# A gMLP stage with half of its row-block transposes moved from TensorE to DMA, and its TensorE order changed

**Profiler page.** The page is one execution under the profiler, slowest core; times in us unless marked ns, Lnnn a source line. Parts: engine busy times, 40 slices in busy tenths (PEclk is TensorE's granted clock), DMA queues, the critical chain, the costliest instruction groups (busy, mean ns, idle before and its releaser), DMA issues.

```text
span 2853.0 us, 50930 instructions; the slowest of 8 cores (2842.9 to 2853.0 us)
## 1 busy us (share of the span) xinstructions
PE 2785.3 (98%) x17343; PEld 1458.3 (51%) x17608; DVE 1822.0 (64%) x2536; ACT 1376.7 (48%) x2441; POOL 766.5 (27%) x1165
## 2 busy tenths in 40 slices
PE   6999999999999999999999999999999999999998
PEld 3566654444444444445666666664444444444443
DVE  2766767758568567584555555558576585675764
ACT  3444444436336355353566556666354353453542
POOL 3222334325234243240000000003232242232322
PEclk9999999999999999999999999999999999999999
DMA  8545596845435435275444544456202112022011
GB/s 159 158 130 141 150 160 131 153 106 90 119 73 98 118 45 126 85 213 139 107 106 107 130 123 108 106 167 223 81 1 75 42 33 75 15 60 75 1 60 45
DMA packets 286783, 294.74 MB, mean 103 GB/s; under 512 B 175936, under 2 KB 221248, under 8 KB 284224
## 3 DMA queue, kind: packets, MB, share of 16 engines
q1 hardware_dynamic: 223824, 223.05, 26.7%
q0 software_dynamic: 62560, 67.90, 14.8%
q10 hardware_dynamic: 144, 0.52, 0.1%
HBM read 198.37 MB, written 126.35 MB: 114 GB/s over the span
## 4 chain that ended last, share of the span: by engine, by line
PE 93%; DMA 2%; issue 2%; DVE 1%; ACT 1%; POOL 1%; DVEq 0%; POOLq 0%; SPq 0%; ACTq 0%
PE ps L787 41%; PE ps L804 21%; PE ps L1099 4%; PE ps L1114 4%; PE ps L1141 4%; PE ps L1128 4%; PE ps L354 3%; PE ps L343 3%; PE ps L378 3%; PE ps L1186 3%; PE ps L1163 2%; DMA big<-a_w_in 1%; PE ps L114 0%; PE ps L367 0%; DMA xf<-big 0%
## 5 line engine op out<-in xcount | busy, mean ns | idle before, releaser
L787 PE MATMUL ps<-big 128*128 128x512 bf16 x5517 | 1213.3, 379 | 11.6 <-DVE big L883 3.8
L787 PEld LDWEIGHTS ps<-big 128*128 128x128 bf16 x5632 | 550.9, 98 | 669.8 <-issue 6.6
L926 POOL TENSOR_TENSOR big<-big 128x512 bf16<-128x512 f32 x352 | 454.4, 1291 | 653.1 <-ACT big L839 643.7
L804 PE MATMUL ps<-big 128*128 128x512 bf16 x2760 | 607.4, 379 | 2.9
L830 ACT ACTIVATE big<-ps,big 128x512 f32<-128x512 f32 x704 | 542.3, 773 | 125.2 <-PE ps L787 124.7
L883 DVE SCALAR_TENSOR_TENSOR big<-ps,big 128x510 f32<-128x510 f32 x704 | 526.5, 748 | 79.6 <-DVE big L880 8.3
L880 DVE SCALAR_TENSOR_TENSOR big<-ps,big 128x511 f32<-128x511 f32 x704 | 525.0, 746 | 60.2 <-ACT big L830 12.2
L131 ACT ACTIVATE big<-big 128x1024 bf16<-128x1024 f32 x192 | 202.7, 1056 | 534.7 <-DVE big L891 251.0
L804 PEld LDWEIGHTS ps<-big 128*128 128x128 bf16 x2816 | 275.4, 98 | 332.4 <-issue 0.2
L139 POOL TENSOR_SCALAR big<-big 128x1 f32<-128x1 f32 x192 | 64.5, 336 | 1356.1 <-ACT big L131 1353.5
L891 DVE TENSOR_TENSOR big<-ps,big 128x1024 f32<-128x1024 f32 x64 | 78.4, 1224 | 446.9 <-PE ps L804 438.6
(11 more groups left out here) (80 smaller groups left out, 1846.1 us busy)
## 6 DMA issues: line engine op xcount, KB each, us to landing
hmid<-big SPq DMA_DIRECT2D x96, 512.0 KB, 2.8
big<-hmid SPq DMA_DIRECT2D x64, 512.0 KB, 4.0
big<-hin SPq DMA_DIRECT2D x32, 512.0 KB, 3.9
xf<-big SPq DMA_DIRECT2D x64, 256.0 KB, 2.3
big<-hmid SPq DMA_DIRECT2D x16, 1024.0 KB, 5.9
hout<-big SPq DMA_DIRECT2D x32, 512.0 KB, 2.7
big<-f_w_in POOLq DMA_DIRECT2D x22, 512.0 KB, 8.1
win<-f_w_in POOLq DMA_DIRECT2D x22, 512.0 KB, 5.6
```

The lines of the kernel that those rows point to most:

```text
L787: ins = e.matmul(c.bank(b + half), lhsT=W[:, k, c0:c0 + 128], rhs=self.hnT[t % 2][:, k, :], start=(k == 0), stop=(k == 7))
L804: ins = e.matmul(c.bank(u + half), lhsT=self.gated[:, k, b * 128:(b + 1) * 128], rhs=self.Wd[:, k, half * 512:(half + 1) * 512], start=(k ...
L926: e.tensor_tensor(out=self.gated[:, j, :], in0=self.accG[n % 3], in1=self.accU[n % 3], op=ALU.mult).then_inc(self.s_prod, 1)
```

**Starting point.**

| | before |
|---|---|
| median of 3 runs | 2853.24 us (2853.04 to 2855.35) |
| profiled execution | 2854.59 us |
| its span, slowest core | 2853.0 us |
| TensorE matmul, busy | 2785.3 us (98%) |
| VectorE, busy | 1822.0 us (64%) |
| ScalarE, busy | 1376.7 us (48%) |
| GpSimd, busy | 766.5 us (27%) |
| share of TensorE in the chain that ended last | 93% |
| TensorE busy, 200 to 300 us (gMLP) | 99.53 us of 100 |
| VectorE busy, 200 to 300 us | 68.49 us of 100 |

**Task.**

```python
def gmlp_mixer(h, w_in, v_norm_g, w_s, b_s, w_out):
    z = jax.nn.gelu(h @ w_in)
    u, v = jnp.split(z, 2, axis=-1)
    v = rmsnorm(v, v_norm_g)
    w = jnp.where(mask[None], w_s, 0)
    v = v.reshape(B, S // 128, 128, 8, 128)
    s = jnp.einsum('gij,bnjgc->bnigc', w, v) + b_s.T[None, None, :, :, None]
    out = u * s.reshape(B, S, 1024)
    return out @ w_out
...
h = h + gmlp_mixer(rmsnorm(h, a_norm_g[l]), ...)
```

**Patch.** In tiles 4 to 15 the even block's normalised rows are transposed by a DMA from SBUF to SBUF, issued by SyncE between two rows of stores; TensorE transposes the odd block alone, and VectorE copies that one alone. TensorE's order in a tile goes from U, S, U, S, V, O, V, T, O to S, U, S, U, V, O, V, O, T. VectorE's copy of the odd block's transposes moves behind vn, ahead of the last res. The semaphore counts are adapted.

```diff
@@
+        self.s_xT = c.sem("a_x_transposed")
...
+    def t_count(self, n):
+
+        return n + 1 if n < 8 else 8 + (n - 7) // 2
...
     def pe_tile(self, e, i):
+        self.pe_S(e, 2 * i)
         self.pe_U(e, i + 1, 0)
-        self.pe_S(e, 2 * i)
+        self.pe_S(e, 2 * i + 1)
         self.pe_U(e, i + 1, 1)
-        self.pe_S(e, 2 * i + 1)
         self.pe_V(e, 2 * i + 2)
         self.pe_O(e, 2 * i)
         self.pe_V(e, 2 * i + 3)
+        self.pe_O(e, 2 * i + 1)
         if i + 2 < NTILE:
             self.pe_T(e, i + 2)
-        self.pe_O(e, 2 * i + 1)
 
     def pe_T(self, e, i):
-        b = self.core.pe_take_unit(e, ("aT", i), ("hnT", self.s_hnT), 2 * i + 2)
+        b = self.core.pe_take_unit(e, ("aT", i), ("hnT", self.s_hnT), self.t_count(2 * i + 1))
...
-        for s in range(2):
+        for s in range(0 if i < 4 else 1, 2):
...
     def pe_U(self, e, i, part):
...
-        e.wait_ge(self.s_hnT, 2 * i + 2)
+        e.wait_ge(self.s_hnT, self.t_count(2 * i + 1))
+        if i >= 4:
+            e.wait_ge(self.s_xT, 16 * (i - 3))
...
     def act_sq_in(self, e, n):
...
-        if n >= 4:
-            e.wait_ge(self.s_T, n - 3 if n < 6 else n - 1)
+        if 4 <= n < 6:
+            e.wait_ge(self.s_T, n - 3)
+        elif 6 <= n < 10 or (n >= 10 and n % 2):
+            e.wait_ge(self.s_T, self.t_count(n - 2))
+        elif n >= 10:
+            e.wait_ge(self.s_xT, 16 * ((n - 10) // 2 + 1))
...
     def dve_tile(self, e, i):
...
         self.dve_vn(e, 2 * i + 2)
         if i + 2 < NTILE:
             self.dve_xn(e, 2 * i + 5)
-            self.dve_hnT(e, 2 * i + 4)
-            self.dve_hnT(e, 2 * i + 5)
         self.dve_xo(e, 2 * i)
         self.dve_vn(e, 2 * i + 3)
+        if i + 2 < NTILE:
+            self.dve_hnT(e, 2 * i + 5)
         self.dve_res(e, 2 * i + 1)
...
     def sp_tile(self, e, i):
         self.sp_row(e, 2 * i - 1)
+        if i + 2 < NTILE:
+            self.sp_xT(e, i + 2)
         self.sp_row(e, 2 * i)
+
+    def sp_xT(self, e, i):
+
+        e.wait_ge(self.s_V, 2 * i - 2)
+        e.wait_ge(self.s_xn, 2 * i + 1)
+        e.dma_start_transpose(out=self.hnT_rows(i)[:, :, 0:128], in_=self.xn_buf(2 * i)).then_inc(self.s_xT, 16)
```

More of the change, by code:

```diff
@@ L527, in dve_hnT @@
         i, s = n // 2, n % 2
-        e.wait_ge(self.s_T, n + 1)
+        e.wait_ge(self.s_T, self.t_count(n))
         e.tensor_copy(out=self.hnT_rows(i)[:, :, s * 128:(s + 1) * 128],
```

**Effect.** The edit cost 0.58% of the run time.

| | before | after |
|---|---|---|
| median | 2853.23 us (2853.04 to 2855.35, 4 runs) | 2869.36 us (2867.92 to 2872.03, 4 runs) |
| ratio to before | | 1.0058 (95%: 1.0046 to 1.0070) |
| span of the profiled execution | 2853.0 us | 2867.7 us |
| TensorE busy, whole span | 2785.3 us | 2795.4 us |
| TensorE waits, 80 to 410 us | 1.9 us (1.3 + 0.4 + 0.2) | 21.8 us (17.0 + 3.6 + 1.2) |

A forecast was written before the change was run, and what follows sets the result against it. TensorE was taken to bound the gMLP stage. Removed transposes save 6 to 7 us, but V's new 1.6 us stall for prod leaves each of 12 boundaries 1.05 us longer, +12.6 us net: 2865.5 us, range 2858.5 to 2870 us.

The forecast's parts named there:

- The sum: Whole kernel: 12 gMLP tile boundaries each 1.05 us later, +12.6 us with the transposes' gain counted, ending at 2865.5 us.
- The step from the last V's end to the next tile's first V: At each tile boundary: V starts 13.4 us after the last V's end, where before it took 12.35 us.
- The time at which TensorE would come to that V without a wait: At each tile boundary: the same work less half the transposes brings TensorE there after 11.8 us.
- The step that failed: At a tile's first V: its PSUM unit, now behind S, waits for the even block's prod, a new stall of 1.6 us.
- The chain through prod: VectorE's res to prod, through ScalarE, GpSimd and xo: 7.37 us with nothing to shorten, res from 5.9 us, prod ending at 13.3.
- 6 to 7 us, and near 2847 us if nothing else moved: TensorE in 12 tiles: 8 of 16 transposes gone save 0.5 to 0.6 us each; chance of over 0.2% faster 0.05.
- 12 boundaries: gMLP tile loop: the 1.05 us delay closes through V, O, V and is paid at each tile boundary, +12.6 us.
- The DMA transpose stays hidden: Even block's xn comes right behind prod, lands 6.1 us later; the U reading it begins more than 12 us later.

**Why the prediction was right in its sum and wrong in a step.**

**The main cause.** The new order puts the transposes of the next tile's rows nearly directly ahead of the work that needs them, the projection U. In each of 12 tiles TensorE's U waits 1.41 us by the profile, 1.57 us from start to start, for VectorE's copy of the transposed rows, which stands in VectorE's queue behind the last vn (the normalising of v); vn in turn waits for gelu, squares and root behind the last V (the projection to v). Against that stand 0.57 us a tile that the transposes moved to the DMA gave back. That makes a tile 1.0 us longer, 12.1 us in all. Another 3.5 us (1.15 and 2.39 us) are waits for PSUM units at the entry to the tile loop, made by putting S, the mixing over tokens, first: every kernel with S first has them, none without. With the transposes late but TensorE's old order of U and S, the kernel took 2871.5 us (ratio 1.0066); with the DMA transposes and the old order throughout it took 2855.2 us beside 2854.5 us of before. The late transposes are thus enough for the loss, but not the only thing that is: with S first and the transposes and their copy back in their old places the kernel still took 2867.5 us (1.0052).

**The sum held.** The forecast was 2865.5 us, with a tile 1.05 us longer; measured 2869.4 us, with a tile of 23.72 us in place of 22.71, so 1.01 us longer. The step from the last V's end to the next tile's first V was put at 13.4 us; it came to 345.07 - 331.70 = 13.37 us. The time at which TensorE would come to that V without a wait, put at 11.8 us, was right too: 13.37 less the 1.57 us stood still.

**The step that failed: where the stall is.** The prediction said that the first V, which now takes its PSUM unit from S, waits 1.6 us for prod (the product with u). V showed no wait; U did, 7.5 us earlier. The prediction traced PSUM units alone, and did not ask of each block moved who reads its result and how soon: the U behind the moved transposes reads their copy. By the rows of before it could have been counted: vn starts 4.04 us after the last V, takes 1.2 us and the copy 0.65 us, so the copy ends near 5.9 us, and TensorE comes to U at 4.4 us. That is a stall of 1.5 us where 1.57 was measured (1.41 in the bracket).

**Why the sum came out nevertheless.** It was luck that the two stalls are of one size. The chain through prod is real and ends almost at the same moment: in one tile of the changed kernel prod ended 0.14 us before V started, in the tile before it 0.40 us. It ended 13.23 and 12.95 us behind the last V, where the forecast had 13.3: vn began after 3.78 us and not 4.04, so res came after 5.58 us and not 5.9, and from res to the end of prod it took 7.65 and 7.37 us. With the copy moved ahead of vn U's wait fell to 0.60 us, and V then waited 0.78 us or more for prod; the kernel took 2873.3 us. With S first and the old place of the transposes V waited 0.2 us or more in every tile. The two stalls overlap and only the longer counts, so naming the wrong one cost nothing in the sum. But a repair aimed at it gains nothing: with S put back behind U and the transposes left last, V no longer waited for prod in the tiles and the kernel took 2871.5 us.

**"6 to 7 us, and near 2847 us if nothing else moved" failed too.** With the DMA transposes alone the kernel took as long as before (1.0006, 0.9995 to 1.0018). The row of 1.18 us for 16 transposes was read as TensorE's cost; eight cost 0.45 us in the rows after, 5.3 us for twelve tiles, and the rest of that row was a wait of some 0.12 us inside it and the modelled end. The premise that failed is that nothing on TensorE waits for another engine there: the transposes that stay wait 0.41 us by the profile (0.58 from start to start) in each tile for xn (the next block's normalised rows), third in VectorE's queue behind O, the projection back. Before, the transposes that were removed ran in that time. That it was this wait is shown by xn put ahead of vn on top of the DMA transposes: the waits vanished, the tile fell from 22.71 to 22.14 us, and the kernel took 2847.9 us beside 2855.5 us of before (0.9976, 0.9966 to 0.9987). So 6.9 us were to be had in the stage, as the forecast had it, but only with VectorE's order changed as well.

**Missed: the loop's entry.** The prediction counted 12 boundaries, and took the entry to the first looped tile for free. There two O stand behind each other, so res, xo, res, xo and prod follow each other on VectorE, each pair through ScalarE and GpSimd, and TensorE waited 1.15 us for a unit freed by res and 2.39 us for one freed by prod. A wait of 0.35 us that the kernel before has there is gone. From the last transposes ahead of the loop to the feed-forward, before took 307.6 us and the changed kernel 323.0 us on four of its eight cores: 15.4 us more, 12.1 in the tiles and 3.3 at the entry, where the forecast had 12.6 in all. On the other four cores it took 324.7 to 325.3 us, as the V behind the wait of 2.39 us ran slowly there: on core 6 its row is 5.30 us where that of core 1 is 3.61, and the granted clock from 105 to 110 us was 0.66 of full on core 6 (part of the stretch at the lower of its two levels) and 1.00 on core 1. Every kernel with S first shows this on four of its cores, and none without it on any. The slowest core of the profiled execution was not among the four, so no run here shows how much of the kernel's time it makes.

**The DMA transpose stays hidden: right.** They landed after 6.6 us (median, 5.8 us with the old order), and no U waited for a DMA. In the order that the change uses they even gave back 0.49 us a tile, 5.9 us in all: the same order with all transposes on TensorE took 2878.7 us. What counts there is probably not TensorE's 0.45 us but the copy of 0.6 us that VectorE is spared, which stood on the chain to U: from the last O's start to U it was 6.42 us with all transposes on TensorE and 5.92 us in the change. The Trainium skill, PSUM — Partial Sum Buffer, section "Engine vs sequencer instructions", states that the queues of ScalarE, VectorE and GpSimd are strict FIFO. The traces agree: the copy of rows that TensorE had transposed by 335.60 started only at 336.68, behind a vn that had itself left VectorE idle for 1.22 us.

**What to carry to other kernels.**

For each block of work that an order moves, write down both what frees its buffer and who reads its result next, with the queue in front of the step between; two chains that end within a few tenths must both be shortened before either pays. Work taken off the busiest engine is worth only what the engine can use: if what stays behind it waits for another engine's queue, the wait takes its place, and the lever is then the order in that other queue. Look at a loop's entry by itself, as its neighbours are not those of the steady state.

**What the runs showed of the hardware.**

- Sixteen 128x128 bf16 transposes have a row of 1.18 us before the change, and in the order-alone kernel the next work starts 0.89 us after they do (343.59 to 344.48); eight take 0.45 us. Of the 1.18 us row 0.17 us are the modelled end, and some 0.12 us were a wait within the merged row that no bracket shows, as its second half's rows came only then; this reading is argued from the end of xn, not measured alone.
- A DMA transpose of a 128x1024 bf16 block kept SyncE's issue for 1.2 to 1.4 us, in one of 12 cases for 2.9 us, and a plain store or load of a row block mostly for 0.32 to 0.34 us. It also came in small packets: the packets of the whole program rose from 286783 to 299455, 1056 for each of the 12 transposes, all under 512 bytes. With the DMA transposes and xn ahead of vn neither showed in the tile, which was as long as TensorE's own work (22.14 us).
- The granted clock of TensorE fell for a short stretch behind two waits of 1.15 and 2.39 us that lay within 8 us, on four of eight cores, in each of the four kernels that have them (mean 0.93 from 95 to 120 us, 1.00 on the other cores). The single wait of 1.4 us in each tile of the changed kernel brought no such fall: from 120 to 380 us the mean granted clock is 1.00 on every core.
